# One step of a hybrid decoder layer: rows of x tile 6 in a buffer of their own, its split and the first partial sums in halves, rotary keys transposed two pages at once

## What was changed

The rows of tile 6 get a buffer `xr6` of their own, and their load is issued right behind that of the own rows; the `xr` counts follow. The gain and the split of tile 6 are done in two halves of the contraction, VectorE doing the first half's gain and GpSimd the second's. The partial sums of the few rows wait for the second half of the weights only at their middle. In the order of stage 1 the gain and split of tile 6 and its statistic come earlier. The load of the cq weights no longer stands behind the wait of the second `xr` load; `w_nope` waits for tile 6's square instead, since `xr6` lies in its place. In stage 2 the 64-wide rotary rows of two pages are transposed as one 128-wide block and emptied in two copies, so that there are 10 steps `dt` in place of 12; the table of the exponential is loaded by a small activation after the square roots. In stage 3 the last scaling gives VectorE 7 blocks of 8 in place of 6. Some semaphores are merged or dropped; those hunks are left out.

```diff
@@ -103,9 +103,11 @@
     return pe.matmul(out, lo_x, hi_w, start=False, stop=last)
 
 
-def few_partials(pe, bank, x_few, kts, w_of, width, start, stop):
+def few_partials(pe, bank, x_few, kts, w_of, width, start, stop, second_half):
 
     for k in kts:
+        if k == KD // 2:
+            pe.wait_ge(*second_half)
         g = k % QUADS
         m = pe.matmul(bank[g * R:(g + 1) * R, 0:width], x_few(k), w_of(k), start=start(k), stop=stop(k),
                       skip_group_check=True, tile_position=(0, g * R))
@@ -119,9 +121,9 @@
 
 def stage1_order():
 
-    o = [("gain", FEW), ("gain", OWN), ("prep", OWN), ("split", "kv", 0), ("split", "kv", 1), ("part", "kv"), ("out", "kv"),
-         ("stat", FEW), ("gain", 6), ("prep", 6), ("split", "k", 0), ("split", "k", 1), ("stat", OWN), ("z", "kv", OWN),
-         ("diag",), ("stat", 6), ("z", "kv", 6), ("part", "k"), ("z", "k", OWN), ("sum", "kv"), ("out", "k"), ("rsb",),
+    o = [("gain", FEW), ("gain", OWN), ("prep", OWN), ("split", "kv", 0), ("split", "kv", 1), ("gain", 6), ("part", "kv"), ("prep", 6), ("out", "kv"),
+         ("stat", FEW), ("split", "k", 0), ("split", "k", 1), ("stat", OWN), ("stat", 6), ("z", "kv", OWN),
+         ("diag",), ("z", "kv", 6), ("part", "k"), ("z", "k", OWN), ("sum", "kv"), ("out", "k"), ("rsb",),
          ("turn", "kv", OWN), ("z", "k", 6), ("sum", "k"), ("z", "cq", "a"), ("turn", "kv", FEW), ("z", "q", "a"),
          ("cqs",), ("cqn",), ("z", "q", "b"), ("turn", "kv", 6), ("nope", 0), ("nope", 1),
          ("qpe", OWN), ("qpe", FEW), ("qlat", 0), ("qlat", 1), ("qlat", 2), ("qlat", 3), ("turnp", OWN), ("turnp", FEW),
...
@@ -340,6 +342,7 @@
     x_own, x_few = xq[:, :, 0:P], xq[:, :, P:Q]
     rsb, g_qT = room.take("rsb", [P, QN]), room.take("g_qT", [P, 3])
     xr = room.take("xr", [P, D])
+    xr6 = Room(nc, side[1], side[1] + 4 * D).take("xr6", [P, D])
     rope = room.take("rope", [P, 9, 3 * RO])
     g_mix = room.take("g_mix", [P, KD])
     g_kv = room.take("g_kv", [P, KVL])
...
@@ -434,28 +437,29 @@
 
             def load_rows(j):
                 i = ROWSTAT["stat", j]
-                if i >= 2:
-                    sp.wait_ge(S["x_sq"], i)
+                if i >= 3:
+                    sp.wait_ge(S["x_sq"], i if i > 3 else 2)
                 sp.dma_start(xr[:], x["xr"][j]).then_inc(S["xr_in"], 16)
 
             sp.dma_start(g_mix[:], x["g_mix"]).then_inc(S["gmix_in"], 16)
             for b, kts in enumerate(KT_HALVES):
                 sp.dma_start(xq[:, kts], x["xqT"][:, kts]).then_inc(S[f"xq_in{b}"], 16)
             load_raw("kv")
-            sp.dma_start(sel[:], x["sel"]).then_inc(S["sel_in"], 16)
-            sp.dma_start(xf_rows[:], x["xf"]).then_inc(S["xf_in"], 16)
+            sp.dma_start(sel[:], x["sel"]).then_inc(S["few_in"], 16)
+            sp.dma_start(xf_rows[:], x["xf"]).then_inc(S["few_in"], 16)
             load_x(6)
             load_raw("k")
             load_rows(OWN)
+            sp.dma_start(xr6[:], x["xr"][6]).then_inc(S["xr6_in"], 16)
             sp.dma_start(ident[:], x["ident"]).then_inc(S["ident_in"], 16)
             sp.dma_start(g_kv[:], x["g_kv"].partition_broadcast(P)).then_inc(S["gain_in"], 16)
             sp.dma_start(rope[:, 6:9, :], x["rope"][:, 6:9, :]).then_inc(S["rope_in"], 16)
-            load_rows(6)
             load_raw("cq")
             sp.dma_start(g_qT[:], x["g_qT"]).then_inc(S["fm_in"], 16)
             sp.dma_start(ropeT[:], x["ropeT"]).then_inc(S["fm_in"], 16)
             sp.dma_start(q_dcy[:], x["q_dcy"].partition_broadcast(P)).then_inc(S["fm_in"], 16)
             load_raw("q")
+            sp.wait_ge(S["x_sq"], ROWSTAT["stat", 6] + 1)
             sp.dma_start(w_nope[:], x["w_nope"]).then_inc(S["uq_in"], 16)
             sp.dma_start(w_qpe[:], x["w_qpe"]).then_inc(S["uq_in"], 16)
             sp.dma_start(w_ukT[:], x["w_ukT"]).then_inc(S["uq_in"], 16)
...
@@ -495,7 +499,10 @@
                 t, g = xt[x_slot(j)][:], g_mix[:]
                 eng.wait_ge(S[f"xt_in{x_slot(j)}"], 16 * slot_loads(j))
                 eng.wait_ge(S["x_g"], i)
-            eng.tensor_tensor(t, t, g.unsqueeze(2).to_broadcast([P, t.shape[1], t.shape[2]]), ALU.mult).then_inc(S["x_g"], 1)
+            if j == 6:
+                t, g = t[:, KT_HALVES[half]], g[:, KT_HALVES[half]]
+            eng.tensor_tensor(t, t, g.unsqueeze(2).to_broadcast([P, t.shape[1], t.shape[2]]), ALU.mult
+                              ).then_inc(S["x6_g" if j == 6 and half == 0 else "x_g"], 1)
 
         @block.gpsimd
         def _(pool):
@@ -506,7 +513,7 @@
             pool.wait_ge(S["gmix_in"], 16)
             for s in ORDER1:
                 if s[0] == "gain" and s[1] not in (OWN, FEW, 5):
-                    gain(pool, s[1])
+                    gain(pool, s[1], half=1)
                 elif s[0] == "rsb":
                     pool.wait_ge(S["fm_in"], 48)
                     pool.wait_ge(S["rsb_out"], 1)
...
@@ -616,18 +623,26 @@
             for s in ORDER1:
                 if s[0] == "prep":
                     j, i = s[1], PREP[s]
+                    wait_slot_multiplied(act, j)
+                    if j == 6:
+                        act.wait_ge(S["x6_g"], 1)
+                        act.activation(x_hi[1][:, KT_HALVES[0]], xt[1][:, KT_HALVES[0]], ACT.Copy).then_inc(S["x6_hi"], 1)
+                        act.wait_ge(S["x_g"], i + 1)
+                        act.activation(x_hi[1][:, KT_HALVES[1]], xt[1][:, KT_HALVES[1]], ACT.Copy).then_inc(S["x_hi"], 1)
+                        continue
                     act.wait_ge(S["x_g"], i + 1)
-                    wait_slot_multiplied(act, j)
                     act.activation(x_hi[x_slot(j)][:], x_of(j), ACT.Copy).then_inc(S["x_hi"], 1)
                 elif s[0] == "stat":
                     j, i = s[1], ROWSTAT[s]
                     n = rows(j)
 
-                    rows_of = xf_rows if j == FEW else xr
+                    rows_of = {FEW: xf_rows, 6: xr6}.get(j, xr)
                     if j == FEW:
-                        act.wait_ge(S["xf_in"], 16)
+                        act.wait_ge(S["few_in"], 32)
+                    elif j == 6:
+                        act.wait_ge(S["xr6_in"], 16)
                     else:
-                        act.wait_ge(S["xr_in"], 16 * i)
+                        act.wait_ge(S["xr_in"], 16 * max(1, i - 1))
                     act.activation(rows_of[:], rows_of[:], ACT.Square, accum_out=ss[0:n, j:j + 1]).then_inc(S["x_sq"], 1)
                     act.wait_ge(S["x_sq"], i + 1)
                     act.activation(sd[0:n, j:j + 1], ss[0:n, j:j + 1], ACT.Sqrt, bias=k.eps[0:n, :], scale=1.0 / D
...
@@ -734,12 +749,21 @@
                                                 op0=ALU.mult, op1=ALU.mult)
 
             for s in ORDER1:
-                if s[0] == "gain" and s[1] in (OWN, FEW, 5):
+                if s[0] == "gain" and s[1] in (OWN, FEW, 6, 5):
 
                     dve.wait_ge(S["gmix_in"], 16)
                     gain(dve, s[1])
                 elif s[0] == "prep":
                     j, i = s[1], PREP[s]
+                    if j == 6:
+                        first, second = KT_HALVES
+                        dve.wait_ge(S["x6_hi"], 1)
+                        dve.tensor_tensor(x_lo[1][:, first], xt[1][:, first], x_hi[1][:, first].bitcast(F32), ALU.subtract
+                                          ).then_inc(S["x6_lo"], 1)
+                        dve.wait_ge(S["x_hi"], i)
+                        dve.tensor_tensor(x_lo[1][:, second], xt[1][:, second], x_hi[1][:, second].bitcast(F32), ALU.subtract
+                                          ).then_inc(S["x_lo"], 1)
+                        continue
                     dve.wait_ge(S["x_hi"], i)
                     dve.tensor_tensor(x_lo[x_slot(j)][:], x_of(j), x_hi[x_slot(j)][:].bitcast(F32), ALU.subtract
                                       ).then_inc(S["x_lo"], 1)
@@ -944,13 +968,12 @@
                     pe.wait_ge(S["x_g"], 2)
                     r = RAW.index(g)
                     pe.wait_ge(S[g + "_half_in"], 16)
-                    pe.wait_ge(k.raw_in[r % 2], 16 * (r // 2 + 1))
                     if i:
                         pe.wait_ge(S["part_out"], i)
                     raw = group(k.raw[r % 2], g)
                     few_partials(pe, bank[:, 3, :], lambda kt: x_few[:, kt, :], range(KD), lambda kt: raw[:, kt, :],
-                                 WIDTH[g], lambda kt: kt < QUADS, lambda kt: kt >= KD - QUADS
-                                 ).then_inc(S["part_ready"], 1)
+                                 WIDTH[g], lambda kt: kt < QUADS, lambda kt: kt >= KD - QUADS,
+                                 (k.raw_in[r % 2], 16 * (r // 2 + 1))).then_inc(S["part_ready"], 1)
                 elif s[0] == "z" and s[1] in ("cq", "q", "g"):
                     g, r = s[1], RAW.index(s[1])
                     pe.wait_ge(S["x_g"], 2)
@@ -978,10 +1001,15 @@
                 elif s[0] == "z":
                     _, g, j = s
```

(64 more changed lines are left out.)

## The computation

```python
def mixer_inputs(h, pos, w_in, g_q, w_uq, g_kv, w_uk):
    z = h @ w_in                                   # h = rmsnorm(x, g_mix); widths q 512, k 512, v 512, g 512, cq 384, kv 320
    q_r, k_r, v_r, g_r, c_q, c_kv, k_pe = jnp.split(z, IN_SPLITS, axis=-1)
    q_r, k_r = rope(q_r), rope(k_r) * RET_DK ** -0.5
    q = rmsnorm(c_q, g_q) @ w_uq
    q_lat = jnp.einsum('bthn,chn->bthc', q[..., :QK_NOPE], w_uk)
    c_kv, k_pe = rmsnorm(c_kv, g_kv), rope(k_pe)
    return q_r, k_r, v_r, g_r, q_lat, rope(q[..., QK_NOPE:]), c_kv, k_pe

# per layer: group A (retention, 4 heads), group B (latent attention, 4 heads), one output projection, conv FFN
o_r, st = retention_chunk(state, q_r, k_r, v_r, log_gamma)        # or retention_prompt for the prompt
past_kv = cache_kv_latent[l][page_table].reshape(DB, past_len, KV_LORA)   # 16 pages of 128 rows, 256 wide
past_pe = cache_k_rope[l][page_table].reshape(DB, past_len, QK_ROPE)      # the same rows, 64 wide
o_lat = mla_attend(q_lat, q_pe, ((past_kv, past_pe, past_mask), (c_kv, k_pe, self_mask)))
hs = hs + mixer_output(o_r, g_r, o_lat, w_uv[l], w_out[l])
f, buf = conv_ffn(rmsnorm(hs, g_ffn[l]), state_ffn_conv[l], w_up[l], conv_w[l], conv_b[l], w_down[l])
y = rmsnorm(hs + f, g_final)
```

## The kernel as it stood

| | us |
|---|---|
| time, median of 3 runs | 396.6 (395.84 to 398.19) |
| the profiled execution's own time | 395.97 |
| its span on the slowest core | 394.4 |
| TensorE busy (PE) | 367.8, 93% |
| VectorE busy (DVE) | 159.8, 41% |
| ScalarE busy (ACT) | 118.1, 30% |
| GpSimd busy (POOL) | 43.7, 11% |
| spans of the 8 cores | 389.8 to 394.4 |
| granted TensorE clock of the cores | 0.991 to 0.998 |

### Its profile

One profiled execution on the slowest core, in us unless ns is written; L12 is line 12 of the kernel. 1 busy time (PEld: TensorE's weight loads), 2 busy tenths in 40 slices (PEclk: granted clock), 3 DMA queues, 4 the chain that ended last, 5 costly groups with the idle time before them and its releaser, 6 DMA issues. The chain is left out here.

```text
span 394.4 us, 7207 instructions; the slowest of 8 cores (389.8 to 394.4 us)
## 1 busy us (share of the span) xinstructions
PE 367.8 (93%) x2601; PEld 322.8 (82%) x2601; DVE 159.8 (41%) x395; ACT 118.1 (30%) x250; POOL 43.7 (11%) x65
## 2 busy tenths in 40 slices
PE   0696999999999999999999999999999999999993
PEld 0474897789889988888875554899999999999993
DVE  1665241432453447444731542024565655520002
ACT  2744014352443551222121222112433332321110
POOL 0201312022351311010213000000000000000001
PEclk9998999999999999999999999999999999999998
DMA  6989867034443000000168905398877876546901
GB/s 170 318 172 275 292 220 271 0 108 160 164 160 109 0 22 2 2 0 2 43 263 230 368 12 197 137 307 321 324 282 264 322 268 233 210 146 212 364 24 55
DMA packets 12082, 69.29 MB, mean 176 GB/s; under 512 B 2640, under 2 KB 3824, under 8 KB 8336
## 3 DMA queue, kind: packets, MB, share of 16 engines
q1 hardware_dynamic: 11760, 66.21, 49.8%
q0 software_dynamic: 288, 2.62, 1.7%
HBM read 67.47 MB, written 1.36 MB: 175 GB/s over the span
## 5 line engine op out<-in xcount | busy, mean ns | idle before, releaser
L101 PE MATMUL banks<-s_w_hi,s_x_hi 128*128 128x512 f32 x128 | 51.6, 403 | 3.6 <-DVE s_kp_ab L733 3.6
L102 PE MATMUL banks<-s_w_lo,s_x_hi 128*128 128x512 f32 x128 | 50.8, 397 | 0.0
L103 PE MATMUL banks<-s_w_hi,s_x_lo 128*128 128x512 f32 x128 | 50.6, 395 | 0.0
L1741 DVE SCALAR_TENSOR_TENSOR s_conv<-s_uT,s_taps,s_conv 128x134 f32<-128x134 f32 x88 | 27.7, 355 | 27.4 <-ACT s_conv L1682 25.1
L1810 PE MATMUL banks<-s_hn,s_wide 128*128 128x134 f32 x320 | 37.0, 277 | 0.0
L1810 PEld LDWEIGHTS banks<-s_hn,s_wide 128*128 128x128 f32 x320 | 36.8, 189 | 0.0
L101 PEld LDWEIGHTS banks<-s_w_hi,s_x_hi 128*128 128x128 f32 x128 | 24.4, 190 | 10.6 <-issue 5.7
L1682 ACT ACTIVATE s_conv<-s_uT,s_taps 128x134 f32<-128x134 f32 x44 | 19.5, 491 | 31.5 <-DVE s_uT L1731 31.5
L103 PEld LDWEIGHTS banks<-s_w_hi,s_x_lo 128*128 128x128 f32 x128 | 24.4, 191 | 5.5
L102 PEld LDWEIGHTS banks<-s_w_lo,s_x_hi 128*128 128x128 f32 x128 | 24.5, 191 | 4.8
L1810 PE MATMUL banks<-s_hn,s_raw 128*128 128x134 f32 x192 | 22.3, 277 | 0.0
(11 more groups left out here) (305 smaller groups left out, 623.3 us busy)
## 6 DMA issues: line engine op xcount, KB each, us to landing
s_wide<-in_w_up SPq DMA_DIRECT2D x5, 2048.0 KB, 10.7
s_raw<-in_w_up SPq DMA_DIRECT2D x4, 2048.0 KB, 9.4
s_wide<-in_w_down SPq DMA_DIRECT2D x3, 1408.0 KB, 10.1
s_raw<-in_w_down SPq DMA_DIRECT2D x3, 1408.0 KB, 6.1
s_xr<-in_xr SPq DMA_DIRECT2D x8, 512.0 KB, 5.0
s_w_out<-in_w_out SPq DMA_DIRECT2D x2, 2048.0 KB, 14.9
s_w_out<-in_w_up SPq DMA_DIRECT2D x2, 2048.0 KB, 8.9
s_xt<-in_xT SPq DMA_DIRECT2D x7, 512.0 KB, 4.9
```

The lines of the kernel that those rows point to most:

```text
L101: pe.matmul(out, hi_x, hi_w, start=first, stop=False)
L102: pe.matmul(out, hi_x, lo_w, start=False, stop=False)
L103: return pe.matmul(out, lo_x, hi_w, start=False, stop=last)
L1741: m = dve.scalar_tensor_tensor(out=conv[:, i % 2, b, :], in0=uT[:, i, b, t:t + CW], scalar=taps[:, i, b, t:t + 1], in1=conv[:, i % 2, b, : ...
```

## A guess before measuring

The kernel was taken as bound by TensorE, busy for 93% of the span. Stage 1's 6.7 us, stage 2's 1.9 and the scaling's 0.1 gave 8.7 off 396.6, 387.9; with new waits 388.8 us, range 386.8 to 391.8.

## Measured

The kernel now needs 1.4% less time.

| | before | after |
|---|---|---|
| time, median of the runs | 396.22 us | 390.69 us |
| ratio to before, 95% interval | | 0.986 (0.982 to 0.990) |
| profiled execution, its span | 395.97, 394.4 us | 390.74, 389.2 us |
| spans of the 8 cores | 389.8 to 394.4 us | 386.4 to 389.2 us |

The kernel is 5.5 us faster, 1.4%; 388.8 us was forecast. The kernel before was measured once more beside it, so that its median is 396.22 us here. Executions like one of 410.41 us of the changed kernel, in which some cores show a lowered mean clock, are not counted in any time of this document.

What follows compares the result with a forecast made beforehand.

Steps and rivals of the forecast that it cites:

- the two large terms: Stage 1, tile 6: the wait for the kv product's bank shortened by 3.1 us, the lowered clock after it avoided, 1.6 us.
- the bank is free about when TensorE arrives, 3.1 us, and the clock 1.6 us: Stage 1: rows of tile 6 squared at about 24.5 cut the 3.58 us wait to 0.5; eight products avoid the lowered clock.
- the partial sums of the few rows cut at the half, 1.1 us: Start of stage 1: half of the 2.36 us of sums runs during the kv weights' transfer, saving about 1.1 us.
- the split in halves removes the 0.89 us wait: Stage 1: TensorE's wait for the low part of tile 6 goes, counted as 0.9 us.
- 0.9 us for the transposes and 0.97 us for the table: Stage 2: four groups of four transposes become two; the exponential's table is loaded ahead of need; together 1.9 us.
- The last scaling, 0.1 us at most: Last scaling: one block moves from GpSimd to VectorE, saving 0.1 us at most.
- Some of it will meet new waits: Part of the gain is lost to new waits on splits and statistics, so 388.8 us in place of 387.9.
- the cq weights, fetched early, delay the tables and rows: Stage 1: the 3.6 us wait and lowered clock return later; then 397 us; chances: same 0.03, slower 0.01.

## Looking back

### Why the prediction was right in sign and range, and where it was off

The forecast was 388.8 us, a sum of 8.7 us off 396.6, less 0.9 for waits not foreseen; 390.69 us was measured, 5.5 us less than the 396.22 of the kernel before. The mechanisms of the two large terms are right. That the time lies within 2 us of the forecast is in part luck: on the mean core stage 1 gained 2.6 us up to the small sums for k (the step behind the k product of tile 6), where the sum had 6.7, and the shortfall was made smaller by a larger gain in stage 2 (2.5 us for 1.9) and by the slowest core gaining more than the mean (5.2 us of span for 4.2).

**The main cause.** The gain has two main sources of about equal size, each measured alone: the buffer of their own for the rows of tile 6, and the shorter stage 2. With only the own buffer for the rows of tile 6, put into the kernel before, it took 392.78 us against 395.68: 2.9 us. With only the two edits in stage 2 (fewer transposes, the table for the exponential loaded early) it took 392.88 us: 2.8 us. With both and nothing else it took 390.64 us where the whole change took 389.94 and the kernel before 394.95, so that they make 4.3 of 5.0 us. Alone they add up to 5.7; the difference is no larger than the intervals, and on the mean core's span it is 0.6 us (1.8 and 2.8 alone, 4.0 together). What the buffer removed is a chain on the slowest core: the load of these rows could not be issued before the own rows were squared, ScalarE was idle for 3.83 us until it landed, the bank of the kv product of tile 6 came free late, TensorE waited for 3.58 us, and of the matmuls after it the first eight took 0.59 to 0.70 us, where those behind them took 0.39. The granted clock from 35 to 40 us was 0.66 of the upper level of 2.4 GHz, hence in part at 1.2 GHz, after TensorE had stood idle; after the change it was 1.00. With the buffer alone, too, the longest of these waits on any core was 0.88 us and the granted clock there 1.00 on all eight. The k product of tile 6 now starts at 31.88 us in place of 35.77, and the small sums for k behind it at 37.52 in place of 42.99.

**Step "the bank is free about when TensorE arrives, 3.1 us, and the clock 1.6 us": right in mechanism, too large in the time.** The rows of tile 6 were squared at 24.6 to 25.5 us, as forecast (24.5). On the core that the profile showed, the two terms gave even 5.4 us for 4.7. But the metric is the slowest core, and that core was the one on which this load had landed last. The same wait was 0.2 to 3.6 us on seven cores and absent on one, 1.45 us on the mean, and the clock fell on three of the eight. When it goes, another core sets the end: the slowest span fell by 2.9 us, the mean by 1.8 us with the buffer alone. The term was sized from one core's row; the spans of the cores, 389.8 to 394.4 us before, had already shown that the others stood better.

**Step "the partial sums of the few rows cut at the half, 1.1 us": wrong in size, nothing is left of it.** With the first partial sums put back into one piece, the changed kernel took 389.36 us, no more than with the halves. The half that starts early makes TensorE pause for about 1 us (1.12 us on core 7) until the rest of the weights lands, and the products behind begin 0.6 us earlier on the mean core, 13.94 us for 14.54. The next step, the partial sums for k, starts at 22.6 us with the halves and without. TensorE waits for no engine between; the early products are spaced wider. The forecast took them to run at the same pace whenever they begin.

**Step "the split in halves removes the 0.89 us wait": right on the mean core, absent on the core it was read from.** The kernel with the halved split and the new order but with the sums in one piece reaches the small sums for k at 37.13 us on the mean core, the kernel with only the buffer and the stage 2 edits at 38.39: 1.3 us, for 0.9. The wait for the low part of tile 6, 0.47 us on the mean of the latter, is gone, and so is nearly all of what was left of the wait for the bank (0.47 to 0.08 us). The halves and the order were not taken apart from each other. On core 7 none of it is seen: the sums for kv, the last step before the waits for the bank, start at 30.64 us after and 30.73 before. There the wait of 0.89 us is gone and the products began 0.43 us earlier, but they came to the short spacing of 0.15 us only at 18.28 us, where it had been 15.29: fifteen of them stand 0.27 us apart in place of two, which costs about 1.6 us (13 times 0.12). That moment differs by 2.4 to 4.1 us between the cores of one kernel in all but one of the eight traces, so that the loss on core 7 is not shown to come from the halves.

Together the halves and the order put the whole change 1.2 us ahead of the kernel with the two parts alone at the small sums for k (37.15 us for 38.39), for the forecast 2.0. A wait on VectorE at the end of stage 1 that is 0.37 us longer and an end of the kernel that is 0.2 us longer leave 0.7 us, in span and in time, which is inside the intervals.

The splits sped up less than their halves suggest: VectorE's half of the gain (the multiply by the norm's weights) takes 0.69 us where VectorE is first, but on six of eight cores it took 1.53 us, because GpSimd was at its own half. ScalarE stood idle for 3.13 us until the first half was scaled (17.29 us), and finished the split of the k weights at 23.91 us, 0.8 us later than before, both on core 7. TensorE did not wait for it there.

**Stage 2, "0.9 us for the transposes and 0.97 us for the table": right, a little too small.** Stage 2 is 2.5 us shorter. Up to the scores over the cache it is 1.3 us (29.59 to 28.30 us from the last product of stage 1 on core 7), for eight transposes and the copies and gaps between them; the two waits among them fell from 0.76 to 0.40 us. From there on it is 1.2 us, with the wait of 0.97 us gone. The table load lasts 1.28 us in both traces and only changed its place, from 243.58 to 216.13 us. The two edits were not measured apart. The Trainium skill, "ScalarE: Activation LUTs", section "What ACT_TABLE_LOAD costs", gives 1283 ns for it; the trace agrees.

**"The last scaling, 0.1 us at most": not seen in the time.** With seven blocks of eight on VectorE, GpSimd's share takes 1.41 us in place of 1.55. But the stretch from the second half of the output projection to the end of the span is 136.6 us on the mean core in place of 136.4. No run changed the scaling alone.

**"Some of it will meet new waits": right, though not on the splits and statistics.** On core 7, the slowest, TensorE, earlier by then, waited for 1.44 us for the q weights; no other core did. With the three loads behind them held back until the q weights had landed, TensorE waited for these on no core, but on one core they still took 16.9 us, the waits moved to the later weights (1.21 and 1.30 us), and the time stayed at 390.58 us. So this order of the loads is no better; no other was tried. The gain of stage 1 did not reach the end whole either: on core 7 it was 5.47 us at the small sums for k and 2.90 us at the last product of stage 1 (203.47 us for 206.37), and this wait took 1.44 of the difference.

**The feared way to no gain, "the cq weights, fetched early, delay the tables and rows": did not happen.** Both loads of rows were in place when ScalarE came to them, at 23.82 and 25.24 us on core 7, with no idle time before either on any core.

**Open.** From the q projection to the last product of stage 1, 148.1 to 148.7 us before, the changed kernel takes 148.4 to 149.1 us. One piece is a wait on VectorE before the last state product, 0.53 us for 0.16. It is 0.16 us on every core with the own buffer and the stage 2 edits alone and 0.53 on every core of the changed kernel, so it comes with the rest of the change: the halves, the order or the merged and dropped semaphores. Which of them, and how, is not settled, and neither is the 0.2 us at the end of the span.

### What to carry to other kernels

When the metric is the slowest of many cores, read a wait on all of them before it is put into a sum: if it differs from core to core, as 0 to 3.6 us here, its removal is worth the drop of the largest span and not the longest wait. A buffer shared by two loads, where the second can be issued only when the first has been used, turns the uneven landing of transfers into waits; a second home from space that is not yet in use removed both the wait and the low clock behind it. Starting a piece of work early is worth something only if what follows also ends earlier: here products that began 0.6 us earlier ran at a wider spacing and ended at the same time.

### What the runs showed of the hardware that was not expected

The same 512 KB load, issued within 0.4 us on two cores, took 3.4 us from issue to landing on one and 6.4 us on the other, and let ScalarE start at 27.31 and at 30.73 us.

In the kernel before, the granted clock fell to 0.50 on three of the eight cores, after waits of 1.93, 2.25 and 3.58 us, and stayed at 1.00 on the other five, with waits of 0 to 1.70 us at the same place. On the first two it fell about 1 us after TensorE had taken up work again: on core 2 TensorE went on at 34.12 us with products 0.23 us apart, and from 35.2 us they stood 0.43 us apart. At the start of the kernel the moment at which products of 320 columns go from 0.27 to 0.15 us apart lies anywhere from 15.3 to 18.8 us on the eight cores before, though their first matmuls begin within 0.7 us of each other.

VectorE and GpSimd delayed each other, and who came first decided who paid. In the changed kernel, with and without the sums in halves, the multiply over 128x512 took VectorE 1.53 us on the 13 cores of 16 where GpSimd had begun before it, and 0.69 us on the three where VectorE was first. On these three GpSimd took 1.56 us. Timelines of the two engines in the kernel after, core 7:

```profile
14.26 1.49 DVE L791 TENSOR_TENSOR s_kv_lo<-s_raw,s_kv_hi 128x1280 fp32r<-128x1280 f32 x1 [0.93 <-ACT s_kv_hi L663]
15.67 1.53 DVE L504 TENSOR_TENSOR s_xt<-s_xt,s_g_mix 128x512 f32<-128x512 f32 x1
```

```profile
14.96 1.69 POOL L504 TENSOR_TENSOR s_xt<-s_xt,s_g_mix 128x512 f32<-128x512 f32 x1 [13.43 <-DMA s_xt<-in_xT]
```

The Trainium skill, "SBUF — State Buffer", section "SBUF: two separate sides", says that an operation of VectorE with two inputs in SBUF and one of GpSimd take turns on a shared port pair, the first holding it for its whole length. The order seen agrees, and so does the fixed 1.53 us, though GpSimd had begun anywhere from 0.3 to 1.0 us before. On all 13 cores GpSimd began while VectorE was still at the subtraction before (L791, also with two inputs), and ended 0.98 or 0.99 us after VectorE's multiply had started, whether its own row lasts 1.27 or 1.97 us. It looks as if GpSimd had waited for the subtraction, run for about 1 us, and only then let the multiply run. That reading is inferred from the rows; no run took the subtraction away.
